# Attention output halves added as they leave PSUM, a third turn bank, and fox probabilities scaled by GpSimd before they are transposed

**Profile.** How to read it: one execution, slowest core, us unless ns; L and a number is a source line. 1 busy time by engine, 2 the same in 40 slices (tenths; PEclk the granted TensorE clock), 3 DMA queues, 4 the chain that set the end, 5 groups by cost and what they waited for, 6 DMA issues and landing times.

```text
span 1612.5 us, 26493 instructions
## 1 busy us (share of the span) xinstructions
PE 1561.5 (97%) x10156; PEld 1465.6 (91%) x10156; DVE 1021.9 (63%) x1981; ACT 694.2 (43%) x1376; POOL 207.3 (13%) x360
## 2 busy tenths in 40 slices
PE   8999999999999999888899999999999999999997
PEld 8999999999999999776798899999999999888886
DVE  6645544465556544464675777766677776679865
ACT  6335555566556644242353642222322223434453
POOL 3012222110000010022001000000121212110000
PEclk9999999999999999999999999999999999999998
DMA  6153434434345356969455323332344455776442
GB/s 212 29 161 117 144 114 135 136 104 128 120 136 160 98 148 184 233 214 244 140 164 190 126 79 105 110 105 71 103 152 149 149 159 183 249 226 189 144 129 86
DMA packets 197036, 234.91 MB, mean 146 GB/s; under 512 B 23960, under 2 KB 145338, under 8 KB 196392
## 3 DMA queue, kind: packets, MB, share of 16 engines
q1 hardware_dynamic: 168928, 140.80, 30.9%
q0 software_dynamic: 27984, 92.42, 17.0%
HBM read 171.09 MB, written 62.15 MB: 145 GB/s over the span
## 4 chain that ended last, share of the span: by engine, by line
PE 86%; DVE 6%; DMA 3%; issue 3%; ACT 2%; POOL 0%; SPq 0%; DVEq 0%; ACTq 0%
PE ps L2465 24%; PE ps L2466 24%; PE ps L2467 24%; PE ps L2531 4%; PE ps L2549 3%; PE ps L2571 1%; DMA rinv_ab_a<-rinv_a_d 1%; PE ps L2572 1%; PE ps L2586 1%; PE ps L2778 1%; DMA w_raw<-in_w_out_dram 1%; PE ps L2777 1%; DVE sprob L1696 1%; DVE e_lo L2107 1%; ACT pb_hi L1199 1%
## 5 line engine op out<-in xcount | busy, mean ns | idle before, releaser
L2465 PE MATMUL ps<-h_hi,w_hi 128*128 128x384 f32 (+1 forms) x816 | 274.0, 336 | 1.4 <-DVE h_lo L1668 1.4
L2467 PE MATMUL ps<-h_hi,w_lo 128*128 128x384 f32 (+1 forms) x816 | 266.5, 327 | 0.0
L2466 PE MATMUL ps<-h_lo,w_hi 128*128 128x384 f32 (+1 forms) x816 | 266.2, 326 | 0.0
L2465 PE MATMUL ps<-t_hi,e_hi 128*128 128x272 f32 x704 | 202.7, 288 | 0.9 <-DVE silu L2122 0.9
L2466 PE MATMUL ps<-t_lo,e_hi 128*128 128x272 f32 x704 | 202.9, 288 | 0.0
L2467 PE MATMUL ps<-t_hi,e_lo 128*128 128x272 f32 x704 | 202.1, 287 | 0.0
L2465 PEld LDWEIGHTS ps<-h_hi,w_hi 128*128 128x128 f32 x816 | 153.4, 188 | 3.3 <-DVE h_lo L1668 1.6
L2465 PE MATMUL ps<-b_hi,e_hi 128*128 128x272 f32 x528 | 152.6, 289 | 2.3 <-DVE silu L2122 1.1
L2466 PEld LDWEIGHTS ps<-h_lo,w_hi 128*128 128x128 f32 x816 | 153.6, 188 | 0.5 <-issue 0.5
L2467 PEld LDWEIGHTS ps<-h_hi,w_lo 128*128 128x128 f32 x816 | 153.2, 188 | 0.0
L2466 PE MATMUL ps<-b_lo,e_hi 128*128 128x272 f32 x528 | 152.2, 288 | 0.0
(11 more groups left out here) (373 smaller groups left out, 3627.8 us busy)
## 6 DMA issues: line engine op xcount, KB each, us to landing
w_raw<-in_w_gu_dram SPq DMA_DIRECT2D x104, 256.0 KB, 3.4
w_raw<-in_w_in_dram SPq DMA_DIRECT2D x68, 256.0 KB, 3.3
zg_d<-stg POOLq DMA_DIRECT2D x28, 544.0 KB, 3.0
act_d<-act POOLq DMA_DIRECT2D x44, 272.0 KB, 2.7
s_d<-s_sum POOLq DMA_DIRECT2D x44, 256.0 KB, 3.3
f_raw<-s_d SPq DMA_DIRECT2D x44, 256.0 KB, 2.8
f_raw<-act_d SPq DMA_DIRECT2D x33, 256.0 KB, 2.9
o_d<-ost POOLq DMA_DIRECT2D x64, 128.0 KB, 2.8
```

Of the source, the lines that this page charges most:

```text
L2465: nc.tensor.matmul(out, l_hi, r_hi, start=start, stop=False)
L2466: nc.tensor.matmul(out, l_hi, r_lo, start=False, stop=False)
L2467: return nc.tensor.matmul(out, l_lo, r_hi, start=False, stop=stop)
```

**Old kernel.**

| what | value |
|---|---|
| median of 3 runs | 1614.97 us (1614.87 to 1615.02) |
| the profiled execution: its time, its span | 1614.44 us, 1612.5 us |
| TensorE (PE) busy | 1561.5 us, 97% of the span |
| VectorE (DVE) busy | 1021.9 us, 63% |
| ScalarE (ACT) busy | 694.2 us, 43% |
| GpSimd (POOL) busy | 207.3 us, 13% |
| granted TensorE clock, mean | 0.991 |
| TensorE busy from 650 to 700, 700 to 750, 750 to 800 us | 38.51, 45.23, 43.96 us of 50 each |
| granted clock in the same three stretches | 0.90, 0.94, 0.96 |
| TensorE busy from 350 to 450 us (fox units) | 97.31 us of 100 |

**Task.**

```python
# branch A: sliding-window attention with a sink (8 heads, head_dim 64)
m = max(max(s), sk);  p = exp(s - m)
p = p / (sum(p) + exp(sk - m));            ya = p @ v
# branch B: forgetting attention ("fox", 8 heads, head_dim 64, causal)
s = q @ k.T * SCALE + c[t] - c[s]
p = softmax(where(k_pos <= q_pos, s, NEG)); yb = p @ v
# merge
merged = sigmoid(ga) * (ya @ w_oa) + sigmoid(gb) * (yb @ w_ob)
x = x + merged @ w_out
x = x + swiglu(rmsnorm(x));                y = rmsnorm(x)
```

**Change tried.**

- `outputs_out` (ScalarE) copies only the lower 64 PSUM rows of a duo, and a new `outputs_sum` (VectorE) adds the upper 64 to them; `o_d` and its loads are half as large, and the additions at the merge are gone.
- For each fox unit VectorE inverts the sum (`invert_sum`) and GpSimd multiplies the probabilities in place (`divide`); the fox turn waits for that. The fox reciprocals are no longer transposed, stored, loaded or multiplied by at the merge. The window branch keeps its scaling there.
- The turns of the first 56 fox units go through three PSUM banks (4, 5, 7) instead of two.
- The loads of the first group's fox outputs move ahead (once the third unit of the new rows is done), the loads of its first gates behind; at the end of the fourth new unit ScalarE does the last evacuation ahead of the fox casts.
- The weight split on ScalarE goes behind the copies of the turned probabilities in a step. Some semaphores of the set-up are merged.

```diff
+THREE_FROM, THREE_TO = N_SWA, N_SWA + 56
...
-    o_d = nc.dram_tensor("o_d", [16, P, T], F32, kind="Internal").ap()
+    o_d = nc.dram_tensor("o_d", [16, HD, T], F32, kind="Internal").ap()
     ots_d = nc.dram_tensor("ots_d", [2, P, 4, DEC], F32, kind="Internal").ap()
     rinv_a_d = nc.dram_tensor("rinv_a_d", [8, NT * P], F32, kind="Internal").ap()
-    rinv_b_d = nc.dram_tensor("rinv_b_d", [8, SEQ], F32, kind="Internal").ap()
...
+        group_bank, group_before, in_bank = [], [], {}
+        for u in units:
+            for g in range(u["group0"], u["group1"]):
+                three = THREE_FROM <= u["n"] < THREE_TO
+                b = (4, 5, 7)[(g - units[THREE_FROM]["group0"]) % 3] if three else 4 + g % 2
+                group_bank.append(b)
+                group_before.append(in_bank.get(b))
+                in_bank[b] = g
+        last_in_7 = in_bank[7]
...
-                for x in range(2):
-                    eng.dma_start(raw[64 * e:64 * e + 64, 1 - x, :, 0:w], o_v[part, e, 64 * x:64 * x + 64, :, tok0:tok0 + w]) \
-                        .then_inc(sem(f"ab_landed{g}{part}"), 16)
-
-        def load_sums(eng, g, part):
+                eng.dma_start(raw[64 * e:64 * e + 64, :, 0:w], o_v[part, e, :, :, tok0:tok0 + w]).then_inc(sem(f"ab_landed{g}{part}"), 16)
...
-                    sp.wait_ge(sem("rows_saved"), 16 + 32)
-                    load_rinv(0)
+                    sp.wait_ge(sem("rows_saved"), 16 + 16)
+                    load_sums(sp, 0)
                     sp.wait_ge(s_ready, units[N_STREAM + 2]["piece1"])
                     for slot in range(2):
                         sp.wait_ge(sem(f"ot_saved{slot}"), 16 * (N_DUOS // 2))
                     load_ab(0)
-                    sp.wait_ge(misc_ready, turn_index[("cache", 3, 3)] + 1)
-                    sp.wait_ge(new_lo_done, 8)
-                    load_first_gates(0)
-                    load_first_gates(1)
                 if s < 2:
                     load_cache(s + 2)
                 if s < 3:
                     load_block(32 + s)
                 if s == 2:
+                    sp.wait_ge(o_ready, N_DUOS + 3)
+                    load_ab(1)
                     load_block(35)
                 if s == 3:
                     sp.wait_ge(s_ready, n_pieces)
                     sp.wait_ge(part_done, n_pieces)
-                    load_ab(1)
-                    load_rinv(1)
+                    sp.wait_ge(misc_ready, turn_index[("cache", 3, 3)] + 1)
+                    sp.wait_ge(new_lo_done, 8)
+                    load_first_gates(0)
+                    load_first_gates(1)
...
+            def divide(n):
+                u = units[n]
+                probs, c = score_room(u)[:, 0:u["width"]], slice(stat_col(u), stat_col(u) + 1)
+                pool.wait_ge(sem("sum_inverted"), n - N_SWA + 1)
+                nc.gpsimd.tensor_scalar(probs, probs, rinv_all[:, c], None, ALU.mult).then_inc(sem("p_divided"), 1)
...
             for step in range(N_STREAM):
+                if N_SWA <= step + 1 < N_STREAM:
+                    divide(step + 1)
...
-            load_sums(pool, 1, 0)
+            pool.wait_ge(sem("ab_lo"), 8)
+            load_sums(pool, 1)
             load_gates(1, 0)
             for slot in range(2):
                 pool.wait_ge(sem(f"abs_saved{slot}"), 64 * 2)
-            pool.wait_ge(sem("ab_scaled"), 8)
+            pool.wait_ge(sem("ab_scaled"), 4)
...
-                nc.scalar.copy(ost[:, m % 2, 0:w], ps[:, out_bank(m), 0:w]).then_inc(ot_evac, 1)
+                nc.scalar.copy(ost[:, m % 2, 0:w], ps[HD:P, out_bank(m), 0:w]).then_inc(sem("ot_half"), 1)
 
             def merged_in_hi(g, part, k):
                 w = 512 if part else GROUPS[g][3]
-                a.wait_ge(sem("ab_scaled"), 4 * (2 * g + part) + k + 1)
-                nc.scalar.copy(rooms[g][("ab_a", "ab_b")[part]][:, 0, k, 0:w], rooms[g][f"raw{part}"][:, 1, k, 0:w]) \
+                a.wait_ge(*((sem(f"ab_landed{g}1"), 32 + 32 * g) if part else (sem("ab_scaled"), 4 * g + k + 1)))
...
                 if p is not None:
-                    evac(p)
+                    evac(p, False)
                 turned_hi_part(n)
+                if p is not None:
+                    split_after(p)
...
                         merged_in_hi(0, 0, k)
+                evac(d + 2)
+                turned_hi(("ots", s))
+                if s == 3:
                     for k in range(4):
                         merged_in_hi(0, 1, k)
-                evac(d + 2)
-                turned_hi(("ots", s))
...
+            def outputs_sum(m):
+                w, bank = 2 * units[2 * m]["rows"], out_bank(m)
+                v.wait_ge(sem("ot_half"), m + 1)
+                nc.vector.tensor_tensor(ost[:, m % 2, 0:w], ps[0:HD, bank, 0:w], ost[:, m % 2, 0:w], ALU.add).then_inc(ot_evac, 1)
+
+            def invert_sum(n):
+                c = slice(stat_col(units[n]), stat_col(units[n]) + 1)
+                v.wait_ge(p_ready, n + 1)
+                nc.vector.reciprocal(rinv_all[:, c], rowsum_all[:, c]).then_inc(sem("sum_inverted"), 1)
...
-            def invert_fox():
-                v.wait_ge(p_ready, N_STREAM)
-                nc.vector.reciprocal(rinv_all[:, N_SWA:], rowsum_all[:, N_SWA:]).then_inc(sem("stats_made"), 1)
-
-            def merged_in_scale(g, part, ks_):
-                w = 512 if part else GROUPS[g][3]
-                raw, r = rooms[g][f"raw{part}"], rooms[g][f"rinv{part}"]
-                v.wait_ge(sem(f"ab_landed{g}{part}"), 96 + 32 * (g == 1 and part == 1))
+            def merged_in_scale(g, ks_):
+                raw, r = rooms[g]["raw0"], rooms[g]["rinv"]
+                v.wait_ge(sem(f"ab_landed{g}0"), 64)
                 for k in ks_:
-                    nc.vector.tensor_tensor(raw[:, 1, k, 0:w], raw[:, 1, k, 0:w], raw[:, 0, k, 0:w], ALU.add).then_inc(sem("o_self"), 1)
-                for x, k in enumerate(ks_):
-                    v.wait_ge(sem("o_self"), chain[0] + x + 1)
-                    nc.vector.tensor_tensor(raw[:, 1, k, 0:w], raw[:, 1, k, 0:w], r[:, k, 0:w], ALU.mult).then_inc(sem("ab_scaled"), 1)
-                chain[0] += len(ks_)
+                    nc.vector.tensor_tensor(raw[:, k, :], raw[:, k, :], r[:, k, :], ALU.mult).then_inc(sem("ab_scaled"), 1)
...
             for n in range(N_STREAM):
+                if N_SWA <= n + 1 < N_STREAM:
+                    invert_sum(n + 1)
                 turned_lo_part(n)
                 if n + 2 < N_STREAM:
...
+                if n >= 5 and n % 2:
+                    outputs_sum((n - 5) // 2)
...
                 R, nb = u["rows"], len(u["v"])
-                pe.wait_ge(p_ready, n + 1)
+                pe.wait_ge(*((sem("p_divided"), n - N_SWA + 1) if u["kind"] == "fox" else (p_ready, n + 1)))
                 for g in range(u["group0"] + first, min(u["group0"] + end, u["group1"])):
-                    if g >= 2:
-                        pe.wait_ge(*emptied(g - 2))
+                    if group_before[g] is not None:
+                        pe.wait_ge(*emptied(group_before[g]))
+                    elif group_bank[g] == 7:
+                        pe.wait_ge(misc_done, turn_index[("tok", B_KB + 7, 2)] + 1)
...
-            turn_one(("rinv", 1))
```

More of the change, by code:

```diff
@@ L330, in build_program @@
         pa_lo = [place(f"pa_lo{m}", [P, 2, 2, P], F32R, at=PROBT + 6144 - 2048 * m) for m in range(2)]
-        ost = place("ost", [P, 2, 2 * P], at=C0)
+        ost = place("ost", [HD, 2, 2 * P], at=C0)
         rowsum_all = place("rowsum_all", [P, N_STREAM], at=N0 + 6912)
@@ L335, in build_program @@
         sink_all = place("sink_all", [P, N_SWA], at=N0 + 8640)
-        rinv_rows = [place("rinv_rows0", [N_SWA, P], at=Q0 + 16896), place("rinv_rows1", [N_STREAM - N_SWA, P], at=OTOK + 9216)]
+        rinv_rows = place("rinv_rows", [N_SWA, P], at=Q0 + 16896)
         qf_hi = [place(f"qf_hi{s}", [P, SEQ], F32R, at=Q0 + 17408 * s) for s in range(2)]
@@ L383, in build_program @@
             for part, k in enumerate(("ab_a", "ab_b")):
-                rooms[g][f"raw{part}"] = place(f"{k}_raw{g}", shapes[k], at=H0 + at[k])
-                rooms[g][f"rinv{part}"] = place(f"rinv_{k}{g}", [P, 4, ntok], at=H0 + ((122624, 151808), (86016, 148224))[g][part])
+                raw_at = at[k] + 16 * ntok if (g, part) != (0, 1) else 87040
+                rooms[g][f"raw{part}"] = place(f"{k}_raw{g}", [P, 4, ntok], at=H0 + raw_at)
+            rooms[g]["rinv"] = place(f"rinv{g}", [P, 4, ntok], at=H0 + (122624, 86016)[g])
         b1_hi, b1_lo = (place(n, [P, KD, HALF], F32R, at=H0 + 17408 * k) for k, n in enumerate(("b1_hi", "b1_lo")))
@@ L544, in build_program @@
                 turns_at[6 * i + 4 + 2 * part].append(("tok", B_KB + i, part))
-        turns_at[head_start(0) + 6].append(("rinv", 0))
+        turns_at[THREE_TO + 1].append(("rinv",))
         for c in range(4):
@@ L548, in build_program @@
         order = [ev for step in range(N_STREAM) for ev in turns_at[step]]
-        order.append(("rinv", 1))
```

(91 more changed lines are left out.)

**After the run.** The edit saved 1.0% of the run time.

| | before | after |
|---|---|---|
| median | 1614.99 us | 1598.57 us (1597.95 to 1599.13) |
| ratio to before, 95% interval | | 0.9895 [0.9878, 0.9912] |
| span of the profiled execution | 1612.5 us | 1596.2 us |

The account below looks back on a forecast made before the run. The prediction took TensorE to set the time nearly everywhere, with its idle stretches and slow clock to be won: 9.9 + 1.5 + 6 + 1 + 2 - 2 = 18.4 us, so 1596.5 us, range 1588 to 1606.

Parts of the forecast that it names:

- The idle stretch before the merge: TensorE between the new units and the first merge product: 9.9 of 11.36 us idle go, plus 1.5 us of clock.
- The `w_out` stretch of the first group: TensorE's 10.7 us of waits for split weights: less load traffic wins 6 us, and 1 us of clock.
- The stream: Fox turns: third bank wins 2 us; reciprocal and GpSimd multiplication between exponential and turn, mostly hidden, cost 2 us.
- The third bank: Turns in the stream: a third PSUM bank attacks 5.0 us of turn waits, of which 2 us are counted.
- The way to a slower time: GpSimd, also issuing stores in order, late for most of 64 fox turns: 0.6 us each, 38 us, 1635 us; slower 0.09.

**Why the prediction was right, and where its terms were off.**

The prediction was 1596.5 us with a range of 1588 to 1606; the time is 1598.57 us. The main cause of the gain is what the change did to the merge of the first group: with both halves of an output added as they leave PSUM, the merge loads half the outputs and adds nothing, and 21.4 us of idle and slow-clock time on TensorE went there (10.81 + 0.64 + 9.96 us by the two traces). With the fox scaling put back at the merge and the rest of the change kept, 17.7 of these 21.4 us stayed won, and the kernel took 1592.0 us, less than the change itself. No run put the doubled outputs back, so the share of the halves is found by difference and not shown by itself. The other half of the change, GpSimd's scaling, cost 9.1 us in the stream; some 4.2 us were won there otherwise, so the stream became 4.85 us longer. That the forecast came within 2.1 us is partly luck: the merge gave 3.0 us more than was counted, and the stream took 4.85 us that were counted as nothing.

- *The idle stretch before the merge: 9.9 us and 1.5 us of clock.* The sum was right, 11.4 us, by two errors that cancel: 10.81 us of idle time went, and only 0.64 us in the products behind it. The reason was that the bank of the first product hung on an evacuation which stood on ScalarE behind the fox casts, and these on loads, additions and multiplications. That chain is real, but its first link alone is worth little: with nothing but the evacuation put first, the kernel before took 1614.4 us (ratio 0.9992 [0.9982, 1.0001]), since TensorE then stood 8.85 us for the fox operand itself, whose last load landed at 684.09 us and which then took VectorE 7.4 us. The operand is what had to come earlier. With halved outputs it did, even with the fox reciprocals still loaded and multiplied at the merge (1.26 us of wait). The load's new, earlier place was credited too; with the load put back late the time was 1599.2 us, so that was no cause. What the missing additions and the halved loads each gave was not tried apart, and neither was the new place of the first gates' loads. The traces speak against the gates as the main cause: in the kernel before they had landed by about 664 us (issued from 651.6 us, 11.5 us at most to landing), when the fox loads had only begun to be issued (662.06 us), and the 7.4 us on VectorE do not hang on them. With the fox load put back late, ahead of the gates' loads, the halves landed within 8.4 us of their issue at 664.7 us, some 10 us before ScalarE cast them.

- *The `w_out` stretch of the first group: 6 us of waits and 1 us of clock.* In the main right, and too small: 9.96 us, 6.9 of it waits and 3.0 clock. The prediction said that VectorE sat 20.48 us in the load of the second group's window reciprocals, with a weight split behind it, and that a weight load took 13.62 us among that traffic. The first figure was misread: 20.48 us is how long the load took, and VectorE stood 4.65 us for it. The long stops of TensorE, 4.77 and 4.78 us, came behind weight loads for which ScalarE stood. Of the timelines before, VectorE's and then ScalarE's:

```profile
750.83 0.76 DVE L1754 TENSOR_TENSOR ab_a_raw<-ab_a_raw 128x576 f32<-128x576 f32 x1 [4.65 <-DMA rinv_ab_a<-rinv_a_d]
```

```profile
743.88 1.04 ACT L1143 CAST w_hi<-w_raw 128x1024 fp32r<-128x1024 f32 x1 [5.10 <-DMA w_raw<-in_w_out_dram]
...
769.40 1.04 ACT L1143 CAST w_hi<-w_raw 128x1024 fp32r<-128x1024 f32 x1 [6.08 <-DMA w_raw<-in_w_out_dram]
```

  The two are linked: the last of these loads, the one of 13.62 us, was issued only at 755.4 us, behind the weight split that the reciprocals had held up. After the change one stop is left, of 3.90 us, behind a weight load of 13.38 us, and VectorE no longer stands for the reciprocals. The clock was the mis-sized part: each of the longer stops was followed by a first product of about 0.8 us and several of 0.43 us, at 1.2 instead of 2.4 GHz, and with one long stop left of two the granted clock of the stretch rose from 0.91 to 0.97, which is 3.0 us of busy time and not 1. With the fox sums back at the merge the stretch took 52.2 us: the missing fox reciprocals are worth 2.9 of the 10 us, and 7.0 are left for the halved outputs and whatever else the change did there, which no run tried apart.

- *The stream: 2 us won by the third bank, 2 us lost to GpSimd.* This step failed on both sides: the bank gave some 1 us, GpSimd's multiplication took 9.1 us, and the net was 4.85 us lost instead of 0. GpSimd was allowed once to twice the exponential's 793 ns, most of it hidden behind the projection piece and the products between; it took 1773 ns in the same stretch of the program, 2.2 times (1728 ns over all 64 units), and not all of it was hidden. By width, in the stream of the kernel after (busy us, mean ns, idle before), beside the exponential of the widest unit:

```profile
L998 POOL TENSOR_SCALAR sprob<-sprob,rinv_all 128x1024 f32<-128x1024 f32 x8 | 22.8, 2847 | 1.7 <-DVE rinv_all L1760 1.6
...
L998 POOL TENSOR_SCALAR sprob<-sprob,rinv_all 128x128 f32<-128x128 f32 x8 | 4.8, 596 | 1.2 <-DVE rinv_all L1760 1.2
...
L1207 ACT ACTIVATE sprob<-sprob,negm_all 128x1024 f32<-128x1024 f32 x8 | 9.2, 1150 | 12.7 <-DVE negm_all L1723 12.7
```

  From 128 to 1024 columns that is (2847 - 596) / 896 = 2.5 ns a column. And GpSimd works in order: its store of a duo waits for VectorE's sum of that duo, and the next multiplication stands behind the store. At one of the longest waits (GpSimd's timeline, then TensorE's):

```profile
362.43 0.55 POOL L988 DMA_DIRECT2D o_d<-ost  x1 [3.42 <-DVE ost L1755]
363.02 2.21 POOL L998 TENSOR_SCALAR sprob<-sprob,rinv_all 128x768 f32<-128x768 f32 x1
```

```profile
365.28 0.88 PE L2575 MATMUL ps<-ident,sprob 128*128 128x128 f32 x6 [1.12 <-POOL sprob L998]
```

  GpSimd stood 3.42 us for the sum (L1755), issued the store (L988) in 0.55 us, then multiplied (L998) for 2.21 us, and the turn (L2575) came 1.12 us late. Without the multiplication, with the fox probabilities left unscaled, the kernel took 1588.9 us, and the merge began 9.1 us sooner. The same scaling by VectorE at the merge costs 3.7 us. So GpSimd's part is a net loss of some 6 us (spans of 1596.2 and 1590.2 us; ratios to the kernel before of 0.9895 [0.9878, 0.9912] with it and 0.9850 [0.9833, 0.9866] with the sums at the merge).

- *The third bank.* The 5.0 us of turn waits that it was to attack were waits for a bank, but by the traces the bank came late because ScalarE's copies stood behind a weight split. With two banks the changed kernel took 1599.5 us against 1598.6, and without the multiplication 1590.1 against 1588.9; of those waits none came back with the multiplication and 1.3 us without it. The bank is worth some 1 us, which the intervals do not tell from nothing. Without GpSimd's multiplication the last evacuation ahead of the merge comes 4.5 us sooner than in the kernel before with only that evacuation put first (674.52 against 679.01 us), with two banks as with three. This fits the split's new place behind the copies, which was not run by itself.

- *The way to a slower time* was GpSimd late for most of the 64 fox turns, at 0.6 us each. It was late for 16, with 0.5 us on average (8.1 us), so the mechanism came true at a fifth of that price.

**What to carry to other kernels.**

Where two halves of a result are only ever used as a sum, add them when they leave PSUM: the load and the room are halved and the addition is gone at the place where everything waits. Before an instruction goes between two others that follow each other on the critical path, price it on the engine that is to run it and look at what stands ahead of it in that engine's order; work that VectorE can do in an idle stretch may cost less than the same work on an idle engine inside the loop. When an operand and a bank are late together, moving one alone uncovers the other.

**What the runs showed of the hardware.**

GpSimd's fp32 multiplication by one scalar per partition, in place, took 0.60 us for 128 columns and 2.85 us for 1024; VectorE's fp32 subtraction of two 128x1024 tiles took 1.22 us in the same kernel. The Trainium skill, "GPSIMD Engine Reference", section 4.1 "Engine selection", advises VectorE for elementwise work and calls GpSimd roughly line-rate for operations with one input. The trace bears out the advice and not the remark on one input: at 1024 columns this operation took 2.3 times VectorE's subtraction and 2.5 times ScalarE's exponential of the same tile (1.15 us), though spans on GpSimd are rough in these profiles.

The clock: in the `w_out` stretch of the kernel before, each of the two stops of 4.8 us was followed by products of 0.79 or 0.80 us and then 0.43 us instead of 0.23 us, the lower of the two levels, while a stop of 1.14 us there was followed by a first product of 0.50 us only. The slow products need not begin right behind the stop: in the kernel before with only the last evacuation put first, a stop of 4.15 us was followed at 745.46 us by a first product of 0.50 us and three at full clock, and only then by seven at 0.43 us.
